# Expert outputs fetched per token from DRAM in place of scatter matmuls, in a two-layer mixture-of-experts trunk

## The diff under test

For pairs 0 to 6 the scatter is gone. `y` is stored to a DRAM buffer `y_rows` on ScalarE's queue; each token's two row numbers and weights are worked out once per layer (`make_dest`). In the last pair GpSimd fetches, for each of the two token tiles and each of a token's two experts, 128 rows by indirect DMA into `xn`, and VectorE adds them, weighted, to `x`. Only the last pair is scattered by matmul. The down product now runs one half after the other, so that the first half of `y` can be copied early; the gather of the next pair stands half before and half after the turning of the activation. The pairs are written out in place of the hardware loops.

```diff
+STORED = PAIRS - 1
+NO_ROW = 8192
...
+    y_rows = nc.dram_tensor("y_rows", (2 * STORED * CAP, D), F32, kind="Internal").ap()
...
-            with sp.Fori(0, PAIRS - 1) as j:
+            for j in range(PAIRS - 1):
...
+            def turn_activation(j):
+                pe.wait_ge(s["act_ready"], cum(l, "act_ready", j + 1))
                 for f in range(FT):
                     m = nc.tensor.transpose(ps[:, 4, f * P:(f + 1) * P], act_in[:, f * P:(f + 1) * P], ident)
                 m.then_inc(s["act_turned"], 1)
 
-            def pair(j, last=False):
+            def turn_pick():
+                pe.wait_ge(s["pickw_ready"], cum(l, "pickw_ready", 1))
+                for t in range(TT):
+                    m = nc.tensor.transpose(ps[:, 2, t * P:(t + 1) * P], pickw[:, t, :], ident)
+                m.then_inc(s["pick_turned"], 1)
+
...
-                pe.wait_ge(s["added"], cum(l, "added", 4 * j + 1))
-                if not last:
+                if last:
+                    turn_pick()
+                    turn_activation(j)
+                else:
                     pe.wait_ge(s["picked"], cum(l, "picked", j + 2))
-                    gather()
-                    pe.wait_ge(s["act_ready"], cum(l, "act_ready", j + 1))
-                    turn_activation()
-
-                pe.wait_ge(s["y_act"], cum(l, "y_act", j + 1))
-                pe.wait_ge(s["y_dve"], cum(l, "y_dve", j + 1))
-                for n in range(4):
-                    if n == 1 and not last:
-                        pe.wait_ge(s["xg_ready"], cum(l, "xg_ready", 2 * j + 3))
-                    if n == 2 and not last:
-                        pe.wait_ge(s["xg_ready"], cum(l, "xg_ready", 2 * j + 4))
-                    if n == 3:
-                        if last:
-                            pe.wait_ge(s["act_ready"], cum(l, "act_ready", j + 1))
-                            turn_activation()
-                        pe.wait_ge(s["actT_ready"], cum(l, "actT_ready", j + 1))
-                    scatter(n)
-                pe.wait_ge(s["pickw_ready"], cum(l, "pickw_ready", j + 1))
-                for t in range(TT):
-                    m = nc.tensor.transpose(ps[:, 0, t * P:(t + 1) * P], pickw[:, t, :], ident)
-                m.then_inc(s["pick_turned"], 1)
+                    gather(0, KT // 2)
+                    turn_activation(j)
+                    gather(KT // 2, KT)
+                if j:
+                    pe.wait_ge(s["y_act"], cum(l, "y_act", j))
+                    pe.wait_ge(s["y_dve"], cum(l, "y_dve", j))
+                else:
+                    pe.wait_ge(s["route_done"], cum(l, "route_done", 1))
+                pe.wait_ge(s["actT_ready"], cum(l, "actT_ready", j + 1))
                 w2 = [got(E_DOWN), got(E_DOWN + 1)]
-                for f in range(FT):
-                    for half in range(2):
+                for half in range(2):
+                    for f in range(FT):
                         for a in range(2):
                             m = mm(ps[a * CAP:(a + 1) * CAP, 5 + half, :], actT[:, f, a * CAP:(a + 1) * CAP],
                                    w2[a][:, f, half * 512:(half + 1) * 512],
                                    start=(f == 0), stop=(f == FT - 1))
                             if f == FT - 1 and half == 1:
                                 m.then_inc(piece_used, 1)
-
-            with pe.Fori(0, PAIRS - 1) as j:
+                    if half == 0:
+                        m.then_inc(s["down_half"], 1)
+
+            for j in range(PAIRS):
                 pair(j)
-            pair(PAIRS - 1, last=True)
-
-            pe.wait_ge(s["pickT_ready"], cum(l, "pickT_ready", PAIRS + 1))
-            pe.wait_ge(s["y_act"], cum(l, "y_act", PAIRS + 1))
-            pe.wait_ge(s["y_dve"], cum(l, "y_dve", PAIRS + 1))
-            pe.wait_ge(s["added"], cum(l, "added", 4 * PAIRS + 1))
+
+            pe.wait_ge(s["pickT_ready"], cum(l, "pickT_ready", 1))
             for n in range(4):
+                if n % 2 == 0:
+                    y_half = "y_dve" if n else "y_act"
+                    pe.wait_ge(s[y_half], cum(l, y_half, PAIRS))
                 scatter(n)
...
-            with act.Fori(0, PAIRS) as j:
+            for j in range(PAIRS):
                 used(act, l, ATT_PIECES + E_GATE + 1, j)
                 A(th, ps[:, 0, :], ACT.Tanh, scale=0.5).then_inc(s["th_ready"], 1)
+                if j == PAIRS - 1:
+                    act.wait_ge(s["pick_turned"], cum(l, "pick_turned", 1))
+                    A(pickT[:], ps[:, 2, 0:TT * P].rearrange("p (t n) -> p t n", t=TT), ACT.Copy
+                      ).then_inc(s["pickT_ready"], 1)
                 act.wait_ge(s["act_turned"], cum(l, "act_turned", j + 1))
                 A(actT[:], ps[:, 4, :].rearrange("p (f n) -> p f n", f=FT), ACT.Copy
                   ).then_inc(s["actT_ready"], 1)
-                act.wait_ge(s["pick_turned"], cum(l, "pick_turned", j + 1))
-                A(pickT[:], ps[:, 0, 0:TT * P].rearrange("p (t n) -> p t n", t=TT), ACT.Copy
-                  ).then_inc(s["pickT_ready"], 1)
-                used(act, l, ATT_PIECES + E_DOWN + 1, j)
+                act.wait_ge(s["down_half"], cum(l, "down_half", j + 1))
+                if j:
+                    act.wait_ge(s["y_stored"], cum(l, "y_stored", 16 * j))
                 A(y[:, 0:512], ps[:, 5, :], ACT.Copy).then_inc(s["y_act"], 1)
+                if j < STORED:
+                    act.wait_ge(s["y_act"], cum(l, "y_act", j + 1))
+                    act.wait_ge(s["y_dve"], cum(l, "y_dve", j + 1))
+                    act.dma_start(y_rows[j * P:(j + 1) * P, :], y).then_inc(s["y_stored"], 16)
...
-            pool.wait_ge(s["wo_out"], cum(l, "wo_out", 1))
-            nc.gpsimd.memset(y[:, 0:512], 0.0).then_inc(s["y_act"], 1)
-            nc.gpsimd.memset(y[:, 512:1024], 0.0).then_inc(s["y_dve"], 1)
-            nc.gpsimd.memset(pickT[:], 0.0).then_inc(s["pickT_ready"], 1)
             inverse_rms(1)
+            pool.wait_ge(s["dest_ready"], cum(l, "dest_ready", 1))
+            pool.wait_ge(s["gathered"], cum(l, "gathered", 2 * PAIRS))
+            pool.wait_ge(s["y_stored"], cum(l, "y_stored", 16 * STORED))
+            for n in range(2 * TT):
+                t, r = n // 2, n % 2
+                if t:
+                    pool.wait_ge(s["yg_added"], cum(l, "yg_added", r + 1))
+                at = r * TT + t
+                nc.gpsimd.indirect_dma_start(
+                    xn[:, r, :], None, y_rows, bass.IndirectOffsetOnAxis(ap=dest_i[:, at:at + 1], axis=0),
+                    bounds_check=2 * STORED * CAP - 1, oob_is_err=False).then_inc(s[f"yg_in{r}"], 16)
             inverse_rms(2)
...
+            def make_dest():
+
+                slots, weights = (v[:].rearrange("p t n -> p (t n)") for v in (slot_of, weight))
+                do(V.tensor_scalar(srow, slots, float(CAP), float(NO_ROW), ALU.is_gt, ALU.mult))
+                do(V.tensor_tensor(srow, srow, slots, ALU.add))
+                srow_t = srow.rearrange("p (t n) -> p t n", t=TT)
+                do(V.tensor_tensor(srow_t, srow_t, rows.unsqueeze(1).to_broadcast([P, TT, NE]), ALU.add))
+                V.scalar_tensor_tensor(out=svalid, in0=srow, scalar=float(2 * STORED * CAP), in1=weights,
+                                       op0=ALU.is_lt, op1=ALU.mult)
+                for r in range(2):
+                    for t in range(TT):
+                        V.scalar_tensor_tensor(out=placed[:, r, t, :].rearrange("p (g e) -> p g e", g=NG),
+                                               in0=above[:, t, :].unsqueeze(1).to_broadcast([P, NG, EPG]),
+                                               scalar=float(r),
+                                               in1=onehot[:, t, :].unsqueeze(2).to_broadcast([P, NG, EPG]),
+                                               op0=ALU.is_equal, op1=ALU.mult)
+                do(V.scalar_tensor_tensor(out=srow, in0=srow, scalar=float(2 * STORED * CAP), in1=srow,
+                                          op0=ALU.is_lt, op1=ALU.mult))
+                flat = placed[:].rearrange("p r t n -> p r (t n)")
+                for v, out_v in ((srow, dest), (svalid, dest_w)):
+                    do(V.tensor_tensor(placed_x[:], flat, v.unsqueeze(1).to_broadcast([P, 2, TT * NE]), ALU.mult))
+                    do(V.tensor_reduce(out_v[:], placed_x[:].rearrange("p r (t n) -> p r t n", t=TT), AX.X, ALU.add))
+                V.tensor_copy(dest_i[:], dest[:].rearrange("p r t -> p (r t)")).then_inc(s["dest_ready"], 1)
+
+            def add_stored(n):
+
+                t, r = n // 2, n % 2
+                dve.wait_ge(s[f"yg_in{r}"], cum(l, f"yg_in{r}", 16 * (t + 1)))
+                if r:
+                    dve.wait_ge(s["yg_added"], cum(l, "yg_added", n))
+                V.scalar_tensor_tensor(out=x[:, t, :], in0=xn[:, r, :], scalar=dest_w[:, r, t:t + 1],
+                                       in1=x[:, t, :], op0=ALU.mult, op1=ALU.add).then_inc(s["yg_added"], 1)
...
```

(130 more changed lines are left out.)

## What the kernel has to compute

```python
def hierarchical_moe(h, w_rg, b_rg, w_re, b_re, w_gate, w_up, w_down):
    ...
    gsel = jnp.argmax(glog, axis=-1)
    ...
    within = jnp.take_along_axis(elog, gsel[:, None, None], axis=1)[:, 0]
    tv, ti = lax.top_k(within, TOP_K_IN_GROUP)          # 2 of the 4 experts of one group
    ew = jax.nn.softmax(tv, axis=-1) * gw
    ...
        a = jax.nn.silu(jnp.einsum('td,edh->teh', tok, w_gate[sl])) * jnp.einsum('td,edh->teh', tok, w_up[sl])
        y = y + jnp.einsum('teh,ehd->td', a * gate_g[..., None], w_down[sl])
```

## Baseline

| | |
|---|---|
| measured time | 939.23 us |
| the profiled execution: own time, span | 939.59 us, 937.8 us |
| TensorE (PE) matmuls busy | 871.4 us, 93% |
| VectorE (DVE) busy, ScalarE (ACT) busy, GpSimd (POOL) busy | 284.2, 147.0, 17.9 us |
| scatter matmuls (L661) | 65.7 us, 144 records |
| gather matmuls (L651) | 66.8 us, 512 records |
| gate and up (L688), down (L721) | 209.2 and 113.4 us |
| VectorE add of one scattered bank, 128x512 (L1222) | 688 ns each, 72 of them |
| HBM read, written | 255.36 MB, 1.05 MB |

### Its profile

How to read it: one execution, slowest core, us unless ns; L and a number is a source line. 1 busy time by engine, 2 the same in 40 slices (tenths; PEclk the granted TensorE clock), 3 DMA queues, 4 the chain that set the end, 5 groups by cost and what they waited for, 6 DMA issues and landing times.

```text
span 937.8 us, 10895 instructions
## 1 busy us (share of the span) xinstructions
PE 871.4 (93%) x4192; PEld 481.1 (51%) x4192; DVE 284.2 (30%) x862; ACT 147.0 (16%) x397; POOL 17.9 (2%) x27
## 2 busy tenths in 40 slices
PE   3999999699999999998979999996999999999895
PEld 3887674354444434433368856645443444434342
DVE  2311580323323123213230118605212332222223
ACT  2010480100000000001111007601000000000111
POOL 2000000000000000000020000000000000000000
PEclk9999999789999999999979999997999999999998
DMA  9784207329999999995214922162699999999301
GB/s 384 305 358 180 91 1 285 119 101 393 430 429 428 428 429 427 430 425 222 61 78 180 356 93 91 40 275 90 255 392 428 430 428 430 428 426 428 137 0 45
DMA packets 18882, 256.87 MB, mean 274 GB/s; under 512 B 2080, under 2 KB 2080, under 8 KB 3232
## 3 DMA queue, kind: packets, MB, share of 16 engines
q1 hardware_dynamic: 17984, 245.93, 63.4%
q10 hardware_dynamic: 864, 10.49, 2.8%
HBM read 255.36 MB, written 1.05 MB: 273 GB/s over the span
## 4 chain that ended last, share of the span: by engine, by line
PE 84%; issue 5%; DVE 5%; DMA 3%; ACT 2%; POOL 0%; DVEq 0%; SPq 0%; POOLq 0%; ACTq 0%
PE ps L688 23%; PE ps L450 13%; PE ps L443 12%; PE ps L721 11%; PE ps L651 7%; PE ps L661 6%; DMA ring<-w_expert_up_dram 2%; PE ps L552 2%; PE ps L561 1%; PE ps L551 1%; PE ps L586 1%; PE ps L427 1%; ACT hT L790 1%; PE ps L484 1%; PE ps L759 1%
## 5 line engine op out<-in xcount | busy, mean ns | idle before, releaser
L688 PE MATMUL ps<-ring,work 128*64 128x512 f32 x960 | 209.2, 592 | 2.5 <-DVE work L1212 2.1
L450 PE MATMUL ps<-ring,hT 128*128 128x512 f32 (+2 forms) x448 | 154.9, 505 | 4.1 <-ACT hT L790 2.7
L688 PEld LDWEIGHTS ps<-ring,work 128*64 128x64 f32 x960 | 71.4, 137 | 136.6 <-issue 136.5
L450 PEld LDWEIGHTS ps<-ring,hT 128*128 128x128 f32 x448 | 76.3, 190 | 79.1 <-issue 73.7
L443 PE MATMUL ps<-hT,ring 128*128 128x256 f32 x512 | 113.7, 384 | 2.0 <-ACT hT L790 2.0
L721 PE MATMUL ps<-ring,work 128*64 128x512 f32 x512 | 113.4, 595 | 0.0
L443 PEld LDWEIGHTS ps<-hT,ring 128*128 128x128 f32 x512 | 98.1, 193 | 17.0 <-ACT hT L790 2.8
L651 PEld LDWEIGHTS ps<-work,xn 128*128 128x128 f32 x512 | 63.8, 206 | 12.1 <-issue 11.4
L721 PEld LDWEIGHTS ps<-ring,work 128*64 128x64 f32 x512 | 35.4, 137 | 66.6 <-issue 66.6
L661 PE MATMUL ps<-work 128*128 128x512 f32 x144 | 65.7, 596 | 3.4 <-DVE work L1259 2.0
L651 PE MATMUL ps<-work,xn 128*128 128x128 f32 x512 | 66.8, 293 | 0.6 <-DVE work L1196 0.6
(11 more groups left out here) (159 smaller groups left out, 577.8 us busy)
## 6 DMA issues: line engine op xcount, KB each, us to landing
ring<-w_expert_up_dram SPq DMA_DIRECT2D x32, 2048.0 KB, 15.9
ring<-w_expert_down_dram SPq DMA_DIRECT2D x32, 2048.0 KB, 11.8
ring<-w_expert_gate_dram SPq DMA_DIRECT2D x28, 2048.0 KB, 13.4
ring<-w_in_dram SPq DMA_DIRECT2D x10, 2048.0 KB, 10.5
ring<-w_out_dram SPq DMA_DIRECT2D x4, 2048.0 KB, 8.6
work<-w_expert_gate_dram ACTq DMA_DIRECT2D x4, 2048.0 KB, 9.9
ring<-w_ple_gate_dram SPq DMA_DIRECT2D x4, 2048.0 KB, 15.4
ring<-w_cmp_k_dram SPq DMA_DIRECT2D x2, 2048.0 KB, 14.8
```

The source lines that it names most:

```text
L450: m = mm(ps[:, bank, c:c + n], hT[:, k, t * P:(t + 1) * P], w[:, k, col:col + n], start=(k == 0), stop=(k == KT - 1))
L688: m = mm(ps[a * CAP:(a + 1) * CAP, b, :], xg[:, k, a * CAP:(a + 1) * CAP], w2[a][:, k, :], start=(k == 0), stop=(k == KT - 1))
```

## Timing with the edit

Slower: a run takes 3.6% more time than it did.

The changed kernel takes 971.97 us (median, 971.13 to 976.08) against 939.29 us before: a ratio of 1.036, 95% interval 1.033 to 1.0389, slower by 32.7 us where 936.4 was forecast. The profiled execution took 971.13 us, with a span of 969.3 us.

A forecast was written before the change was run, and what follows sets the result against it. It took the weight transfers, at 429 GB/s beside a busy TensorE, as the bound. Per layer 0.8 - 2.8 - 0.7 + 1.3 = -1.4 us, for two layers -2.8, from 939.2 to 936.4 us, range 925 to 948.

The forecast's parts named there:

- The weights bound the loop, so that the saved matmuls bring nothing there.: First layer's expert stage: TensorE alone could gain over 20 us, but weight transfers allow only 6.5 us up to 390.23.
- The six stores ahead of it cost the same DMA engines 7.3 us, so that the seventh pair's down product comes 0.8 us later.: Before the seventh pair's down product: stores of 3.15 MB take 7.3 us against 6.5 winnable, so it starts 0.8 later.
- In the last pair the step from the up to the down product falls from 5.24 to about 2.4 us.: Last pair, end of up product to down product: 5.24 us shrink to about 2.4, saving 2.8 a layer.
- The last scatter need not wait for both copies of y, 0.7 us.: Final scatter: it no longer waits for both copies of y, one taking 0.70 us on the path; 0.7 saved a layer.
- Store, fetches, adds, fetches, adds take about 24 us and end with the last down product, 1.3 us exposed, since a load of 560 KB had landed in 4.4 us.: After the seventh pair: the new chain ends near 24 us, just as the last down product ends; 1.3 us exposure allowed.
- The strongest way to slower: fetches of 8 us in full queues, 946 us.: Last pair: indirect fetches take some 8 us each, delaying the last copy about 6 us a layer; 946 us; slower 0.32.

The follow-up runs named there:

- run 556: Not a run label: 556 counts fetch packets. That run is the changed kernel with four landing buffers, no fetch waiting for an add; 969.64 us.

## Looking back

### Why the prediction was wrong

The main cause of the slowdown: the stores and fetches were put on DMA engines that the weights already filled, and the last fetches, on which the end of the layer waits, get only a small share of them. Without fetches and adds the kernel took 939.9 us, against 937.9 for the kernel before on the same chip and 1.036 times before with them: that is some 32 us. Without the stores too it took 926.8: another 13.1 us.

*The weights bound the loop, so that the saved matmuls bring nothing there.* Right in kind. The seven pairs lost 25.6 us of TensorE work a layer, and without any store or fetch the loop got only 2.7 and 4.7 us shorter; TensorE then waits 27 us for the up weights.

*The six stores ahead of it cost the same DMA engines 7.3 us, so that the seventh pair's down product comes 0.8 us later.* The cost of the stores was about right (the loop is 6.9 and 9.1 us longer with them), the delay too small: from the first to the last pair the loop grew by 4.3 and 5.7 us. I took the landing of the down weights as the bound. The traces show TensorE waiting for the up weights, which come two pieces ahead of the down weights: 3.7 us of waiting, until 383.2 us, in the seventh pair of layer 1. Behind that the up product and the gather must still come before the down product. That up product was slower as well: 8.78 us after the wait against 6.87 (half of 13.75) unbroken.

*In the last pair the step from the up to the down product falls from 5.24 to about 2.4 us.* Right: 417.13 to 419.45 us in the changed kernel, 2.3.

*The last scatter need not wait for both copies of y, 0.7 us.* Not won in the changed kernel: VectorE's copy stands behind the adds, and its 0.70 us are on the chain. Without the fetches and adds the stretch behind the loop was 5.3 and 3.3 us shorter than before, where this gain and the one above were put at 3.5 together.

*Store, fetches, adds, fetches, adds take about 24 us and end with the last down product, 1.3 us exposed, since a load of 560 KB had landed in 4.4 us.* This is the step that failed: the price of a transfer on this chain. The 4.4 us were those of a load that ran alone: from 436 to 447 us of the kernel before the DMA engines moved 0.59 MB, and 0.57 of that was this load. The sum was not closed either: three transfers of 4.4 us and four adds of 1.4 make 18.8, and no term is named for the other 5 us. Beside the weights the last store took 11.1 us and the fetches 11.0 to 15.7 in layer 1, and the last add ended 44.4 us after the seventh pair's down product, not 24. TensorE stood idle before the last scatter for 20.1 us in layer 1 and 7.2 in layer 2. With the next weights held back until the adds were done, the same fetches landed in 4.3 to 5.3 us, near the assumed price, and 18.3 us of layer 1's stretch behind the loop were won back; the kernel then took 951.5 us.

The reason is a share, not a chain or GpSimd. With a landing buffer for every fetch, and all four issued within 4.1 us, the kernel still took 969.6 us and the fetches landed 6.2 us apart. In 24 us of that run 556 packets of fetches (3.6 KB each in the mean) passed beside 554 of weights (14.6 KB). The Trainium skill, "DMA: Bandwidth & Descriptors", section "Queues, rings and completion order", says that each DMA engine takes turns between the queues that have work, a packet at a time; the trace agrees, with 556 against 554 of the profile's packets. In the changed kernel itself it was 138 against 142 from 421 to 427 us. That packets of another size would change the share was not tried. The share explains 6.2 us of a fetch; alone a fetch landed in 4.3 to 5.3 us, of which 0.52 MB at 429 GB/s are 1.2. With the other 3 to 4 us added, a fetch comes to 9 to 10 us, an estimate, near the 11 measured.

*The strongest way to slower: fetches of 8 us in full queues, 946 us.* The right mechanism, priced too low: the fetches in layer 1 took 11 us and more, and the store ahead of them, which I had left at 4.4 us, 11. It put the delay at 6 us a layer; TensorE waited 20.1 us in layer 1 and 7.2 in layer 2, where the weights end sooner. The range, 925 to 948, missed the time by 24 us.

### What to carry to other kernels

Where the DMA engines are at a share of 1.0, price a new transfer on the path by its share of them, not by the time that a similar one took alone: here, in layer 1, fetches of 0.52 MB landed 6.2 us apart and 11 us or more after their issue beside large weight packets, and in 4.3 to 5.3 us without them. Work taken off TensorE is worth only what the slack of the weights allows (2.7 to 4.7 of 25.6 us here), and traffic put in its place costs about its bytes (the stores lengthened the loop by 6.9 and 9.1 us, where the 3.15 MB of the six that fall into it are 7.3 us at 429 GB/s). If small fetches must land soon, look at what is queued beside them and whether it can wait; holding the weights back won 18.3 us behind layer 1's loop and 0.8 behind layer 2's.

### What the runs showed beyond that

Waiting for weights also lowers TensorE's clock. Around one wait of the kernel after (busy time by stretch, clock, DMA share and GB/s last):

```profile
257.00:261.00 4.00, 0.15 (x2) 0.00 (x0) 0.69 (x1) 0.60 (x1) 0.00 (x0) 1.00 1.06 453
261.00:264.00 3.00, 2.96 (x8) 1.08 (x10) 0.00 (x0) 0.00 (x0) 0.00 (x0) 0.59 0.98 421
264.00:271.00 7.00, 7.00 (x37) 3.34 (x34) 0.69 (x1) 0.00 (x0) 0.00 (x0) 0.93 1.02 431
```

After some 4 us of idling the granted clock is 0.59 in the next 3 us, so mostly at the lower of its two levels, 1.2 GHz, and comes back to 2.4 GHz within the following stretch. Most of the up products after such a wait took 8.4 to 8.8 us, and two 10.0, instead of 6.9; over the kernel the gate and up products on the weight ring were busy for 228.4 us, against 209.2 before. Most of this seems to cost nothing, since the pairs follow one another at the pace of the weights and stores (30.4 to 30.7 us in layer 1) and TensorE waits again in the next pair. Behind the last wait of a layer it lies on the path: 1.9 us in layer 1 and 3.2 in layer 2.
